# A hybrid decoder layer on one core: the expert loop's down matrices requested from a second engine's DMA queue

## The chip, the cores and the metric

The kernel runs on one core of one Trainium2 chip. The metric is the device time of one execution in microseconds (us), as a median of three runs. The profile is one further execution on the chip.

## What is computed

One layer of a decoder trunk over 256 tokens of width 2048, all in float32. Two gated token mixers come first, then a mixture of experts, then a gated per-layer embedding and a norm. The change touches the mixture of experts only:

```python
def expert_block(args):                      # R rows routed to one expert
    xr, e = args
    return (jax.nn.silu(xr @ w_gate[e]) * (xr @ w_up[e])) @ w_down[e]

# N_EXPERTS = 32, D = 2048, F = D_EXPERT = 512, each token goes to 2 experts
# w_gate, w_up: (32, 2048, 512)   w_down: (32, 512, 2048)
```

Each of the three matrices of one expert has 4 MiB, so the 32 experts have 96 matrices and some 403 MB, and every one is read from HBM once.

## The kernel before

The kernel is written by hand, engine by engine, with semaphores; no scheduler orders it. The mixers run first, to about 741 us, then the experts in **passes**, then the per-layer part ("ple") from about 1664 us. A pass takes one expert's window of 32 token slots. The number of passes stands in a table that the kernel computes (`tab`, read with `value_load`); here it is 32, and pass n reads the weights of expert n for n below 31.

**TensorE** does in pass m, in this order (`expert`): the gate product out of the gate's slot, then `gate_done` rises; the eight `combine` products of the pass before; the up product out of the up's slot, then `up_done` rises; the turning of weights, the gathering and turning of the next window, folds; the down product out of the down's slot, then `down_done` rises. ScalarE and VectorE move the results between these.

**The slots.** From pass 2 on every kind of matrix has one slot of 4 MiB: the gate goes to `slot_e` (the upper half of `arena`), the up to `slot_b`, the down to `slot_c` (`hT_all`). A matrix of pass n may be requested only when the same product of pass n-1 has read the slot.

**The requests.** SyncE makes them all, in one loop for the passes 3 to 31 (L390 to L395): wait for `gate_done`, request gate n; wait for `up_done`, request up n; wait for `down_done`, request down n. The transfers of one queue are carried out in the order of their requests. After the loop SyncE requests the first three pieces of the per-layer weights at once (L402). Each transfer raises the semaphore of its slot (`e_in`, `b_in`, `c_in`) by 16 when it has landed, and TensorE waits for `m * 16`.

**GpSimd** does two operations in the whole kernel (L425 and L427, at 518 us) and nothing in the passes.

Line numbers of the profile: L336 is the request of a gate, L339 of an up, L342 of a down; L1571 is the gate and the up product (told apart by their source, `arena` or `slot_b`), L1600 the combine, L1631 the down product; L1191 and L696 copy the down product's result out of PSUM.

Of the kernel before, what the change touches and what calls it, by code (L numbers as in the profile page):

```python
# [21 lines left out]
EXPERTS, GROUPS = 32, 4  # L22
# [16 lines left out]
PROJECT_AT = EXPERTS // 2  # L39
# [76 lines left out]
def build_layer(nc, x, pt, halves, ple_proj, learned, router, consts, masks, w_gate, w_up, w_down, g_final, out):  # L116
    with ExitStack() as ctx:
# [3 lines left out]
        def sem(name):  # L121
            return ctx.enter_context(nc.semaphore(name))
# [19 lines left out]
        def over(name, base, first, n, dt=F32R):  # L142

            return nc.alloc_sbuf_tensor_at(name, [P, n], dt, offset=base + 4 * first)
# [50 lines left out]
        slot_b = over("slot_b", ring_at[2], 0, 2 * HALF, F32)[:, :]  # L195
        slot_c = hT_all[:, :]
        slot_d, slot_e = arena[:, 0:8192], arena[:, 8192:16384]
# [36 lines left out]
        raw_in = [sem(f"raw_in{n}") for n in range(RING)]  # L234
        ple_in = [sem(f"ple_in{n}") for n in range(RING)]
        a_in, b_in, c_in, d_in, e_in = [sem(f"slot_{n}_in") for n in "abcde"]
        gate_done, up_done, down_done = sem("gate_done"), sem("up_done"), sem("down_done")
        x_in = [sem(f"x_in{c}") for c in range(4)]
        first_in = [sem(f"first_in{q}") for q in range(PER_HALF - 1)]
# [59 lines left out]
        def _(sp):  # L299
# [35 lines left out]
            def load_gate(e, slot, landed_in):  # L335
                sp.dma_start(slot, w_gate[one(e)].rearrange("e p f -> (e p) f")).then_inc(landed_in, 16)  # L336

            def load_up(e, slot, landed_in):
                sp.dma_start(slot, w_up[one(e)].rearrange("e p f -> (e p) f")).then_inc(landed_in, 16)  # L339

            def load_down(e, slot, landed_in):
                sp.dma_start(slot, w_down[one(e)].rearrange("e p f -> (e p) f")).then_inc(landed_in, 16)  # L342
# [44 lines left out]
            sp.wait_ge(s["tab_ready"], 1)  # L387
            passes = sp.value_load(tab[0:1, PASSES:PASSES + 1], min_val=EXPERTS, max_val=MAX_PASSES)

            with sp.Fori(3, passes) as n:  # L390
                e = sp.value_load(tab[0:1, bass.ds(n, 1)], min_val=0, max_val=EXPERTS - 1)
                sp.wait_ge(gate_done, n)
                load_gate(e, slot_e, e_in)
                sp.wait_ge(up_done, n)
                load_up(e, slot_b, b_in)  # L395
                sp.wait_ge(down_done, n)
                load_down(e, slot_c, c_in)
# [22 lines left out]
        @block.gpsimd  # L420
        def _(pool):
            tt, copy = nc.gpsimd.tensor_tensor, nc.gpsimd.tensor_copy

            pool.wait_ge(s["om_out"], 2)
            copy(om_hi[:, :], work[:, :]).then_inc(s["om_hi_out"], 1)  # L425
            pool.wait_ge(s["om_hi_out"], 1)
            tt(om_lo[:, :], work[:, :], om_hi[:, :].bitcast(F32), ALU.subtract).then_inc(s["om_done"], 1)  # L427


        @block.scalar  # L430
# [845 lines left out]
        def _(pe):  # L1276
# [274 lines left out]
            def dispatch(n):  # L1551

                pe.wait_ge(s["cols_ready"], n + 1)
                for t in range(TT):
                    for q in range(TILES):
                        ins = mm(mid[WIN * q:WIN * (q + 1), 512:1024], sel[:, t, :], x_t[t][:, 512 * q:512 * (q + 1)],  # L1556
                                 start=t == 0, stop=t == 1)
                ins.then_inc(s["xw_ready"], 1)

            def turn_window(n):  # L1560

                pe.wait_ge(s["xw_out"], n + 1)
                for b in range(4):
                    ins = nc.tensor.transpose(acc[0][:, P * b:P * (b + 1)], xw[:, P * b:P * (b + 1)], ident)  # L1564
                ins.then_inc(s["winT_ready"], 1)

            def half_hidden(bank, w):

                for k in range(DC):
                    rows = slice(WIN * (k % TILES), WIN * (k % TILES + 1))  # L1570
                    ins = mm(bank[rows, :], win[:, k, :], w[:, FE * k:FE * (k + 1)], start=k < TILES, stop=k >= DC - TILES)  # L1571
                return ins

            def folded(k):

                into = (mid[:, 0:FC * WIN], acc[1][:, 0:FC * WIN])[k]
                for c in range(FC):
                    ins = mm(into[:, WIN * c:WIN * (c + 1)], gu_sb[:, FE * k + P * c:FE * k + P * (c + 1)], fold,
                             start=True, stop=True)
                ins.then_inc(s["folded"], 1)  # L1580

            def turn_weights(m):

                pe.wait_ge(s["pair_ready"], m + 1)
                for t in range(TT):
                    ins = nc.tensor.transpose(mid[:, P * t:P * (t + 1)], sel_pair[:, t, :], ident)
                ins.then_inc(s["selT_ready"], 1)

            def combine(m, v):

                if v == 0:
                    pe.wait_ge(s["selT_out"], m + 1)
                if v < 2:
                    pe.wait_ge(s["rows_act"], m * 2 + (ROWS_FROM + v + 1))
                elif v < 4:
                    pe.wait_ge(s["rows_dve"], m * 2 + (ROWS_FROM + v - 1))
                if v >= 4:
                    pe.wait_ge(s["added"], m * 8 + (COUNTED + v - 3))
                n, t = v // 2, v % 2
                mm(big[:, 512 * (v % 4):512 * (v % 4 + 1)], sel_T[:, t, :], y_sb[:, 512 * n:512 * (n + 1)],  # L1600
                   start=True, stop=True).then_inc(s["filled"], 1)

            def expert(m, slots, landed_at, begin=False):

                (gate_in, w_g), (up_in, w_u), (down_in, w_d) = slots
                pe.wait_ge(s["win_ready"], m + 1)
                pe.wait_ge(gate_in, landed_at[0])
                half_hidden(acc[0], w_g).then_inc(gate_done, 1)
                if not begin:
                    for v in range(8):  # L1610
                        combine(m + (-1), v)
                pe.wait_ge(up_in, landed_at[1])
                if not begin:
                    pe.wait_ge(s["hid_ready"], m)
                half_hidden(acc[1], w_u).then_inc(up_done, 1)
                turn_weights(m)
                dispatch(m + 1)
                pe.wait_ge(s["selT_out"], m + 1)
                pe.wait_ge(s["gu_out"], m * 2 + 1)
                folded(0)  # L1620
                turn_window(m + 1)
                pe.wait_ge(s["gu_out"], m * 2 + 2)
                folded(1)
                pe.wait_ge(down_in, landed_at[2])
                pe.wait_ge(s["hid_ready"], m + 1)
                if not begin:
                    pe.wait_ge(s["added"], m * 8 + (COUNTED + -8))
                for n in range(4):
                    for c in range(FC):
                        rows = slice(WIN * c, WIN * (c + 1))  # L1630
                        ins = mm(big[rows, 512 * n:512 * (n + 1)], hid[:, c, :],  # L1631
                                 w_d[:, D * c + 512 * n:D * c + 512 * (n + 1)], start=True, stop=True)
                ins.then_inc(down_done, 1)
# [5 lines left out]
            pe.wait_ge(s["tab_ready"], 1)  # L1639
            passes = pe.value_load(tab[0:1, PASSES:PASSES + 1], min_val=EXPERTS, max_val=MAX_PASSES)  # L1640
            steady = ((e_in, slot_e), (b_in, slot_b), (c_in, slot_c))
            with pe.Fori(2, PROJECT_AT) as m:
                expert(m, steady, (m * 16, m * 16, m * 16))
            pe.wait_ge(s["rows_act"], 2 * PROJECT_AT + ROWS_FROM)
            pe.wait_ge(s["rows_dve"], 2 * PROJECT_AT + ROWS_FROM)
            for v in range(2, 8):
                project(v)
            pe.wait_ge(s["proj_out"], 8)
            with pe.Fori(PROJECT_AT, passes) as m:
                expert(m, steady, (m * 16, m * 16, m * 16))  # L1650
            for v in range(8):
                combine(passes + (-1), v)
                if v in (3, 5):
# [87 lines left out]
```

## Time and profile before

| what | us |
|---|---|
| median of three runs | 1768.47 |
| the three runs | 1767.42, 1768.47, 1771.31 |
| the profiled execution's own time | 1767.22 |
| span of the profile, first to last instruction | 1765.4 |
| TensorE busy in the span | 1620.4 (92%) |
| DMA waits on the chain that ended last | 35% of the span |

The span is 1.8 us shorter than the profiled execution's own time, which is 1.25 us under the median. TensorE's busy time counts pipelined matmuls with modelled ends, so it does not say that TensorE is at its peak. A wait that the profile puts down to a transfer ends when that transfer has landed.

### The profile page before, as it was taken

Reading aid. Unit: us, or ns where it says so; the run is one execution under the profiler, and the core shown is the slowest. Engines: PE = TensorE matmul, PEld = TensorE weight load, DVE = VectorE, ACT = ScalarE, POOL = GpSimd, SP = SyncE. Lnnn points to the kernel's source line nnn. Section 1 sums busy time; section 2 is a strip of 40 time slices with the busy share of each in tenths; the row PEclk is TensorE's granted clock in tenths of the full one; section 3 lists DMA queues with packets and bytes.
Section 4 is the critical chain, followed back from the end, with each engine's and each line's share of the span. In section 5 each row is a group of like instructions: output and inputs, shape, how many; then the busy total and the mean of one; then the engine's idle time right before and its main releaser. Section 6 shows DMA issues by size and latency. Waiting matters only on the chain.

```text
span 1765.4 us, 21502 instructions
## 1 busy us (share of the span) xinstructions
PE 1620.4 (92%) x8810; PEld 988.4 (56%) x8810; DVE 792.0 (45%) x1137; ACT 523.2 (30%) x753; POOL 7.6 (0%) x6
## 2 busy tenths in 40 slices
PE   8999999999999999999888888889798879788997
PEld 6888888888888888733233333233233333333586
DVE  5456676555554564444323232333232323232565
ACT  6553434445544344311111101111101011111364
POOL 0000000000010000000000000000000000000000
PEclk9999999999999999999899988999989899898999
DMA  8443444454455577499999999999999999999751
GB/s 345 172 173 143 170 164 172 162 191 150 184 197 213 192 276 325 167 433 432 430 433 432 431 433 431 432 432 430 433 431 431 433 431 431 432 431 431 326 195 67
DMA packets 27487, 556.93 MB, mean 315 GB/s; under 512 B 3120, under 2 KB 3504, under 8 KB 5808
## 3 DMA queue, kind: packets, MB, share of 16 engines
q1 hardware_dynamic: 27296, 556.21, 76.0%
q8 instruction: 36, 0.59, 0.1%
q14 instruction: 11, 0.09, 0.0%
q10 hardware_dynamic: 144, 0.04, 0.0%
HBM read 554.14 MB, written 2.10 MB: 315 GB/s over the span
## 4 chain that ended last, share of the span: by engine, by line
PE 62%; DMA 35%; ACT 1%; DVE 1%; issue 1%; SPq 0%; DVEq 0%; ACTq 0%
DMA arena<-in_w_gate 34%; PE acc L1356 12%; PE acc L1358 12%; PE acc L1357 12%; PE acc L1571 10%; PE big L1600 2%; PE big L1631 2%; PE big L1404 2%; PE big L1356 2%; PE big L1357 2%; PE big L1358 2%; DMA hT_all<-in_w_down 1%; PE mid L1556 1%; PE big L1530 1%; PE mid L1338 0%
## 5 line engine op out<-in xcount | busy, mean ns | idle before, releaser
L842 DVE TENSOR_TENSOR bite_lo<-ring,bite_hi 128x1024 fp32r<-128x1024 f32 x239 | 293.8, 1245 | 211.7 <-ACT bite_hi L474 210.9
L474 ACT ACTIVATE bite_hi<-ring 128x1024 fp32r<-128x1024 f32 x239 | 252.5, 1060 | 287.4 <-PE acc L1358 287.3
L1356 PE MATMUL acc<-bite_hi,hT_hi 128*128 128x512 f32 x832 | 328.5, 395 | 4.1 <-ACT arena L554 1.6
L1358 PE MATMUL acc<-bite_lo,hT_hi 128*128 128x512 f32 x832 | 324.5, 390 | 0.0
L1357 PE MATMUL acc<-bite_hi,hT_lo 128*128 128x512 f32 x832 | 324.5, 390 | 0.0
L1199 DVE TENSOR_TENSOR ring<-ring,big 128x512 f32<-128x512 f32 x248 | 170.4, 688 | 256.3 <-PE big L1600 256.3
L1571 PE MATMUL acc<-arena,small 128*32 128x512 f32 x1024 | 155.7, 765 | 100.1 <-DMA arena<-in_w_gate 97.9
L1600 PE MATMUL big<-work,small 128*128 128x512 f32 x512 | 228.6, 599 | 0.7 <-ACT work L696 0.7
L1356 PEld LDWEIGHTS acc<-bite_hi,hT_hi 128*128 128x128 f32 x832 | 156.6, 188 | 38.4 <-DVE bite_lo L842 4.6
L1358 PEld LDWEIGHTS acc<-bite_lo,hT_hi 128*128 128x128 f32 x832 | 156.6, 188 | 32.9
L1357 PEld LDWEIGHTS acc<-bite_hi,hT_lo 128*128 128x128 f32 x832 | 156.8, 188 | 31.2
L1600 PEld LDWEIGHTS big<-work,small 128*128 128x128 f32 x512 | 94.5, 190 | 134.8 <-issue 132.9
L1571 PEld LDWEIGHTS acc<-arena,small 128*32 128x32 f32 x1024 | 37.5, 135 | 216.1 <-DMA arena<-in_w_gate 121.5
L1631 PE MATMUL big<-hT_all,small 128*32 128x512 f32 x960 | 129.4, 688 | 18.4 <-DVE small L1185 12.6
L1571 PE MATMUL acc<-slot_b,small 128*32 128x512 f32 x992 | 112.9, 595 | 0.0
L679 ACT ACTIVATE small<-acc 128x512 f32<-128x512 f32 x32 | 19.2, 599 | 313.9 <-PE acc L1571 313.9
L1191 DVE COPY work<-big 128x512 f32<-128x512 f32 x64 | 41.2, 686 | 147.6 <-PE big L1631 147.6
L696 ACT ACTIVATE work<-big 128x512 f32<-128x512 f32 x64 | 34.7, 594 | 188.1 <-PE big L1631 188.1
L674 ACT ACTIVATE small<-acc 128x512 f32<-128x512 f32 x32 | 19.1, 597 | 222.6 <-PE acc L1571 222.6
L1631 PEld LDWEIGHTS big<-hT_all,small 128*32 128x32 f32 x960 | 33.2, 123 | 90.7 <-issue 90.7
L1571 PEld LDWEIGHTS acc<-slot_b,small 128*32 128x32 f32 x992 | 29.4, 109 | 78.8 <-issue 78.8
L1147 DVE TENSOR_TENSOR small<-acc,lrn 128x512 f32<-128x512 f32 x33 | 22.8, 692 | 94.5 <-PE acc L1564 94.5
(276 smaller groups left out, 1429.3 us busy)
## 6 DMA issues: line engine op xcount, KB each, us to landing
arena<-in_w_gate SPq DMA_DIRECT2D x31, 4096.0 KB, 23.1
ring<-in_halves SPq DMA_DIRECT2D x60, 2048.0 KB, 7.8
slot_b<-in_w_up SPq DMA_DIRECT2D x30, 4096.0 KB, 22.5
hT_all<-in_w_down SPq DMA_DIRECT2D x30, 4096.0 KB, 23.0
arena<-in_halves SPq DMA_DIRECT2D x6, 2048.0 KB, 8.1
arena<-in_w_up SPq DMA_DIRECT2D x1, 4096.0 KB, 17.9
slot_a<-in_w_down SPq DMA_DIRECT2D x1, 4096.0 KB, 12.0
slot_b<-in_w_gate SPq DMA_DIRECT2D x1, 4096.0 KB, 12.3
```

Of the source, the lines that this page charges most:

```text
L474: nc.scalar.activation(bite_hi[:, BITE * buf:BITE * (buf + 1)], src, ACT.Copy).then_inc(hi_ready, 1)
L696: nc.scalar.activation(y_sb[:, 512 * k:512 * (k + 1)], big[:, 512 * k:512 * (k + 1)], ACT.Copy).then_inc(s["rows_act"], 1)
L842: tt(bite_lo[:, at], ring[g // PER_HALF % RING][:, quarter:quarter + BITE], bite_hi[:, at].bitcast(F32), ALU.subtract).then_inc(lo_ready, 1)
L1191: nc.vector.tensor_copy(y_sb[:, 512 * k:512 * (k + 1)], big[:, 512 * k:512 * (k + 1)])\
L1199: tt(ys, x_t[v % 2][:, w] if first else ys, big[:, 512 * (v % 4):512 * (v % 4 + 1)], ALU.add)\
L1356: mm(dst, x_hi, y_hi, start=start, stop=False)
L1357: mm(dst, x_lo, y_hi, start=False, stop=False)
L1358: return mm(dst, x_hi, y_lo, start=False, stop=stop)
L1404: ins = mm(big[:, P * m:P * (m + 1)], k_h[:, h, P * b:P * (b + 1)], q_h[:, h, P * b:P * (b + 1)], start=True, stop=True)
L1571: ins = mm(bank[rows, :], win[:, k, :], w[:, FE * k:FE * (k + 1)], start=k < TILES, stop=k >= DC - TILES)
L1600: mm(big[:, 512 * (v % 4):512 * (v % 4 + 1)], sel_T[:, t, :], y_sb[:, 512 * n:512 * (n + 1)], start=True, stop=True).then_inc(s["filled"], 1)
L1631: ins = mm(big[rows, 512 * n:512 * (n + 1)], hid[:, c, :], w_d[:, D * c + 512 * n:D * c + 512 * (n + 1)], start=True, stop=True)
```

## The change

SyncE's loop is split in two. For the passes 3 to 30 it requests gates and ups alone, with the expert's number taken from the loop's counter rather than from the table. The passes from 31 on go as before, from the table, all three on SyncE. GpSimd gets a loop over the passes 3 to 30 that waits for `down_done` and requests the down matrix into the same slot, with a semaphore of its own, `c_pool_in`. TensorE's two loops become one pass written out and three loops, since the downs of the passes 3 to 30 are waited for on `c_pool_in` and counted from the third pass. No transfer is added or removed, no slot changes, and the products are the same.

```diff
+        c_pool_in = sem("slot_c_pool_in")
@@ SyncE
-            with sp.Fori(3, passes) as n:
+            with sp.Fori(3, EXPERTS - 1) as n:
+                sp.wait_ge(gate_done, n)
+                load_gate(n, slot_e, e_in)
+                sp.wait_ge(up_done, n)
+                load_up(n, slot_b, b_in)
+            with sp.Fori(EXPERTS - 1, passes) as n:
                 e = sp.value_load(tab[0:1, bass.ds(n, 1)], min_val=0, max_val=EXPERTS - 1)
                 sp.wait_ge(gate_done, n)
                 load_gate(e, slot_e, e_in)
@@ GpSimd
+            with pool.Fori(3, EXPERTS - 1) as n:
+                pool.wait_ge(down_done, n)
+                pool.dma_start(slot_c, w_down[bass.ds(n, 1)].rearrange("e p f -> (e p) f")).then_inc(c_pool_in, 16)
@@ TensorE
-            with pe.Fori(2, PROJECT_AT) as m:
-                expert(m, steady, (m * 16, m * 16, m * 16))
+            by_pool = (steady[0], steady[1], (c_pool_in, slot_c))
+            expert(2, steady, (32, 32, 32))
+            with pe.Fori(3, PROJECT_AT) as m:
+                expert(m, by_pool, (m * 16, m * 16, m * 16 + (-32)))
@@
-            with pe.Fori(PROJECT_AT, passes) as m:
-                expert(m, steady, (m * 16, m * 16, m * 16))
+            with pe.Fori(PROJECT_AT, EXPERTS - 1) as m:
+                expert(m, by_pool, (m * 16, m * 16, m * 16 + (-32)))
+            with pe.Fori(EXPERTS - 1, passes) as m:
+                expert(m, steady, (m * 16, m * 16, m * 16 + (-16 * (EXPERTS - 4))))
```

SyncE's queue from the loop on, before; DMA rows are requests and the names in brackets are the semaphores that they wait for:

```order
L390 UNCONDITIONAL_BRANCH
L390 ISA
L391 TENSOR_LOAD tab
L391 ISA x2
L336 ISA [waits gate_done]
L336 DMA arena<-in_w_gate 128x8192
L339 DMA slot_b<-in_w_up 128x8192 [waits up_done]
L342 DMA hT_all<-in_w_down 128x8192 [waits down_done]
L390 REGISTER_ALU
L390 COMPARE_AND_BRANCH
```

SyncE's queue at the same place in the changed kernel, where the lines are some numbers higher:

```order
L391 UNCONDITIONAL_BRANCH
L337 ISA [waits gate_done]
L337 DMA arena<-in_w_gate 128x8192
L340 DMA slot_b<-in_w_up 128x8192 [waits up_done]
L391 REGISTER_ALU
L391 COMPARE_AND_BRANCH
L396 UNCONDITIONAL_BRANCH
L396 ISA
L397 TENSOR_LOAD tab
L397 ISA x2
L337 ISA [waits gate_done]
L337 DMA arena<-in_w_gate 128x8192
```

GpSimd's queue in the changed kernel, from its two old operations on:

```order
L431 CAST om_hi<-work 128x2048 [waits om_out]
L433 ISA
L433 TENSOR_TENSOR om_lo<-work,om_hi 128x2048 [waits om_hi_out]
L435 UNCONDITIONAL_BRANCH
L437 ISA [waits down_done]
L437 DMA hT_all<-in_w_down 128x8192
L435 REGISTER_ALU
L435 COMPARE_AND_BRANCH
```

The down request and its wait have left SyncE's loop and stand alone in GpSimd's; SyncE's first loop no longer reads the table.

## Rows read from the trace of the kernel before

**Rows 1.** The page: busy tenths in 40 slices of 44 us, and DMA rate.
```profile
PE   8999999999999999999888888889798879788997
...
DMA  8443444454455577499999999999999999999751
GB/s 345 172 173 143 170 164 172 162 191 150 184 197 213 192 276 325 167 433 432 430 433 432 431 433 431 432 432 430 433 431 431 433 431 431 432 431 431 326 195 67
```

**Rows 2.** Stretches: start:end, length, busy of each engine, granted clock, DMA share, GB/s.
```profile
840.00:1626.00 786.00, 672.36 (x4078) 248.87 (x4074) 249.01 (x487) 96.20 (x196) 0.00 (x0) 0.92 1.00 432
...
1134.40:1139.40 5.00, 5.00 (x28) 1.14 (x32) 0.00 (x0) 0.00 (x0) 0.00 (x0) 0.51 1.00 433
```

**Rows 3.** DMA from 900 to 1500 us: rate in 40 slices, packets, landing.
```profile
GB/s 437 424 435 435 428 435 430 433 435 426 433 435 428 433 437 426 433 437 424 435 434 427 433 430 435 430 430 435 430 430 433 430 433 430 437 428 435 430 430 433
DMA packets 8885, 259.03 MB, mean 432 GB/s; under 512 B 979, under 2 KB 979, under 8 KB 979
...
hT_all<-in_w_down SPq DMA_DIRECT2D x20, 4096.0 KB, 23.0
```

**Rows 4.** Waits: engine, line, releaser: us in total, times, longest.
```profile
PE acc L1571 <- DMA arena<-in_w_gate: 97.9, 26, 6.0
...
PE big L1631 <- DMA hT_all<-in_w_down: 5.8, 8, 0.7
```

**Rows 5.** Timeline, SyncE's requests of 817 to 847 us: start, length, instruction.
```profile
817.44 0.33 SPq L342 DMA_DIRECT2D hT_all<-in_w_down  x1
821.02 0.34 SPq L336 DMA_DIRECT2D arena<-in_w_gate  x1
831.52 0.33 SPq L339 DMA_DIRECT2D slot_b<-in_w_up  x1
840.24 0.33 SPq L342 DMA_DIRECT2D hT_all<-in_w_down  x1
```

**Rows 6.** Timeline around a gate that was waited for; idle before it in brackets.
```profile
1128.40 0.33 SPq L342 DMA_DIRECT2D hT_all<-in_w_down  x1
...
1128.41 1.29 DVE L1191 COPY work<-big 128x512 f32<-128x512 f32 x2 [4.10 <-PE big L1631]
...
1134.34 6.08 PE L1571 MATMUL acc<-arena,small 128*32 128x512 f32 x32 [5.99 <-DMA arena<-in_w_gate]
```

**Rows 7.** Timeline, TensorE and SyncE in the last two passes.
```profile
1604.58 0.33 SPq L336 DMA_DIRECT2D arena<-in_w_gate  x1
...
1625.65 0.33 SPq L342 DMA_DIRECT2D hT_all<-in_w_down  x1
...
1629.89 5.34 PE L1571 MATMUL acc<-arena,small 128*32 128x512 f32 x32 [4.30 <-DMA arena<-in_w_gate]
...
1650.95 5.34 PE L1631 MATMUL big<-hT_all,small 128*32 128x512 f32 x32 [0.57 <-DVE small L1185]
```

**Rows 8.** DMA from 1625 to 1680 us: issue, KB, us to landing.
```profile
hT_all<-in_w_down SPq DMA_DIRECT2D x1, 4096.0 KB, 23.6
```

**Rows 9.** Small transfers of the start, on two queues.
```profile
0.71 0.41 ACTq L517 DMA_DIRECT2D lrn<-in_learned  x1
0.72 0.39 SPq L304 DMA_DIRECT2D cst<-in_consts  x1
...
cst<-in_consts SPq DMA_DIRECT2D x1, 64.0 KB, 2.0
lrn<-in_learned ACTq DMA_DIRECT2D x1, 40.5 KB, 2.2
```

**Rows 10.** Timeline, TensorE's first product of its second loop (pass 16).
```profile
1200.14 3.64 PE L1571 MATMUL acc<-arena,small 128*32 128x512 f32 x32 [1.45 <-ACT proj_all L650]
```

**Rows 11.** GpSimd's own two operations: busy, mean ns of one.
```profile
L427 POOL TENSOR_TENSOR om_lo<-work,om_hi 128x2048 fp32r<-128x2048 f32 x1 | 5.5, 5464 | 0.1
```

## The prediction, made before the changed kernel ran

> **What bounds the kernel now.** I read the slices of the page first [rows 1]. From the 18th slice on, about 741 us, the DMA line stands at 9 and the rate at 430 to 433 GB/s up to 1626 us, while TensorE has gaps. The stretch of 840 to 1626 us has a DMA share of 1.00 at 432 GB/s, and TensorE's granted clock is 0.92 [rows 2]. Then the waits [rows 4]: TensorE waits 97.9 us in 26 places for a gate matrix, 5.8 us for a down, and for no up. So in the passes the DMA engines are the bound, and the question is whether the change makes them faster, or lets them run dry.
>
> A matrix of 4096 KB is 4.19 MB, at 432 GB/s **9.7 us**; a pass has three, **29.1 us**. The request of down 3 stands at 817.44 and that of down 31 at 1625.65 us [rows 5, 7]: 808.2 us for 28 passes, 28.9 each. That is the transfers' pace. TensorE alone is faster: 817.44, 821.02, 831.52, 840.24 us are down, gate, up and down done in a pass without a wait for a matrix [rows 5], so 3.6 + 10.5 + 8.7 = **22.8 us**. After a long wait it is slower: the gate product that waited 5.99 us took 6.08 us at a granted clock of 0.51 (1.2 GHz) [rows 2, 6], where a warm one takes 3.6.
>
> A request lands after some 23 us [rows 3]. A transfer's own part is 9.7, and the small transfers that had nothing ahead of them took 2.0 to 2.2 us in all [rows 9], of which I take 1.8 as fixed. So when SyncE makes a request, some 23 - 9.7 - 1.8 = 11.5 us of older transfers are still to be moved. That is the reserve: a request may come 11 us later before the DMA engines stand still.
>
> **The change part by part.**
>
> *SyncE's loop.* It loses 28 down requests of 0.33 us and 28 table reads. Both lay in SyncE's own waits: the order of its waits (gate, up, down) is the order in which TensorE ends the products, so no request stood behind a foreign wait. In rows 6 the down request and the copy of the down product start within 0.01 us of each other. Gain: nothing.
>
> *TensorE's loops.* One pass written out and one more loop, that is two more loop entries. The first product of the second loop had been idle for 1.45 us, and that until ScalarE's `proj_all`, not for the loop [rows 10]; any microsecond there falls into the 3.8 us (97.9 / 26) that TensorE waits for the gate anyway, or into the reserve. Cost: nothing; without that cover a few us once.
>
> *The down on a queue of its own.* Here the order of the transfers can change. Before, the down waits its turn behind gate and up. Now two queues ask the same 16 DMA engines. The only place where two queues of this trace start together is the first microsecond: 64 KB on SyncE's and 40.5 KB on ScalarE's, requested 0.01 us apart, landed after 2.0 and 2.2 us [rows 9]. So neither waited for the whole of the other, and I take **half and half** as long as both have work. I work a pass out with that, from the request of a down at 0, in the cycle that repeats:
>
> - At 0 the up has 6.9 us of work left, the down 9.7, the gate has landed. TensorE does the gate, done at 3.6, and the next gate is queued behind the up.
> - At half rate the up is through at 13.8 and lands at 15.6. TensorE was ready for it at 3.6 + 6.9 = 10.5 (the 10.5 us from gate to up less a 3.6 us product), so it now waits **for the up**. At the lower clock the up product takes 5, done at 20.5. The next up is queued.
> - The down has 2.8 left at 13.8 and is through at 19.4, beside the gate. It lands at 21.2. TensorE wants it 5.1 after the up product (8.7 less 3.6), at 25.6. Down done at 20.5 + 8.7 = 29.2.
> - The gate has 6.9 left at 19.4, is through at 26.3, lands at 28.1. At 29.1 the next up has 6.9 left: the same state.
>
> So the pass is 29.1 us, and the least work in the queues is 26.3 - 20.5 = **5.8 us**, just before the up request. Less reserve than 11.5, but never dry. The sum over 28 passes is nothing: the same bytes at the same 432 GB/s.
>
> *GpSimd's lag.* No row shows a transfer requested by GpSimd. From below it is as fast as SyncE, 0.33 us; from above I take the longest that GpSimd was busy with one instruction, 5.5 us [rows 11]. I take 0 to 2 us, since two whole small transfers took 2.0 and 2.2 [rows 9]. The cycle has 25.6 - 21.2 = **4.4 us** between the down's landing and its use, so 2 us cost nothing, and 5.5 would cost (below).
>
> At each of these requests VectorE starts its two copies out of PSUM, 1.29 us [rows 6]. The Trainium skill, "SBUF — State Buffer", in its box on the "DVE blocks DMA" trap, says that a DMA from GpSimd has its descriptors written by GpSimd's cores, which VectorE can lock out of SBUF's shared port in certain modes. By that rule the lag grows by those 1.3 us at most; 2 + 1.3 is under 4.4, so the time would still not change. No run here shows it yet.
>
> *The end.* Gate 31 was waited for until 1629.89, and the last down product ended at 1650.95 + 5.34 = 1656.3 us [rows 7]. Down 31 landed at 1625.65 + 23.6 = 1649.3 [rows 7, 8]. However the order of the others changes, the 93 matrices from gate 1 on still end at 1649.3, and the last product can't end before 1649.3 + 5.3 = 1654.6: a gain of at most 1.7 us. On the other side, the down products now end later beside the transfers. Before, 11.5 us of other work were left when a down was done; in the cycle above 6.9 are, 4.6 us later. That puts the end of down 30 at 1625.65 + 4.6 = 1630.3, and a warm pass of 22.8 ends at 1653: the transfers still decide. If the downs get all of the engines, gate and up come a whole down later, the end of down 30 is at some 1625.65 + 9.7 = 1635.4, and 22.8 (24 with one cold product) more are 1658 to 1659.4: +3 us. I take +0.5, near the middle of -1.7 and +3.
>
> Sum against the profiled execution: 1767.2 + 0 + 0.5 = 1767.7; the median of the runs is 1.25 higher, so **1769.0 us**. Its own range is -1.7 to +3: 1766.8 to 1771.5.
>
> **The rivals.**
>
> *The rate itself changes* (either sign). Two queues might close the small dips in the rate, or add some. The slices of rows 3 go from 424 to 437 GB/s around 432. At 437 the 808 us become 799, -9 us: 1759.5. At 435, -5.6 us: 1763. At 424, +15 us: 1784. For a gain: there are dips. Against: the DMA share is already 1.00 [rows 2], and the slices that differ are 15 us long, so part of it is where a slice cuts a packet.
>
> *The down starves* (slower). If GpSimd's queue gets less than its half, the down comes last of the three. It must be used 29.1 - 3.7 - 1.8 = 23.6 us after its request; its 9.7 us fit into that only with a share over 9.7 / 23.6 = **0.41**. Below that TensorE waits for each down with the gate and the up already landed, and the DMA engines have nothing to do from the down's last byte to the next request: 1.8 + 3.7 warm, or 1.8 + 5.3 after the wait. That is 5.5 to 7.1 us a pass, 28 times: +154 to +199 us, **1922 to 1967**. Before 840 us nothing of it would be seen. For it: the packets are large now (8885 packets less 979 small ones for 259 MB are 32.8 KB each [rows 3]), and if GpSimd's were 4 KB and the engines alternated packet by packet, its share would be 1/9. Against: the two small transfers of rows 9.
>
> The Trainium skill, "DMA: Bandwidth & Descriptors", section "Queues, rings and completion order", says that each DMA engine goes round the queues that have work and drains one whole packet of several descriptors from a queue before it switches. By that rule the shares go by packet size: equal sizes give the cycle above, larger ones for GpSimd a down that lands sooner, and both keep 1769; only smaller ones give 1922 and more. The rows of before show sizes for SyncE's queue alone.
>
> *GpSimd is late.* With a lag of 5.5 us and half shares the down lands at 5.5 + 19.4 + 1.8 = 26.7 and its product ends at 32: a pass of 30.4 to 31.3, +1.3 to +2.2 us, 28 times: +36 to +62, **1805 to 1830**. It decides from 4.4 us on.
>
> *It does not do what it says*: the engines carry the transfers out one after the other whatever the queue. Then the order stays, or the down goes in front of an up; the passes stay at 29.1 us, 1768 to 1771.
>
> **How the numbers follow.** A measurement of this kernel tells a difference of about 0.2%, 3.5 us, from none. Equal shares or larger, small lag, no change of rate (with the case that nothing happens): 0.54, all within 0.2%. Rate up: 0.12, faster. Rate down: 0.15, slower. The down starves: 0.11, slower. GpSimd late: 0.08, slower. So faster 0.12, same 0.54, slower 0.34. The range leaves out the starved and the late down, 0.19, and holds the rates: 1760 to 1786. The likeliest case alone is 1766.8 to 1771.5.
>
> **What would show it.** Right: DMA share 1.00 and 432 GB/s from 840 to 1626 us; the waits for the gate mostly gone and waits of some 5 us for `slot_b` in their place; downs landing in some 21 us, gates and ups in 22 to 24; down requests 29 us apart. Larger share: downs landing in 12 to 15. Starved: waits at L1631, downs landing over 24 us, DMA share 0.8 to 0.85. Late: a gap of over 4 us between `down_done` and the first byte. Wrong altogether: a rate other than 432 with the share at 1.00, or a time of passes other than 28.9.

## The result, and the profile after

The changed kernel is slower: 1786.1 us, median of 6 runs (1781.7 to 1792.5), beside 1769.8 for the kernel before, a ratio of 1.0102 with a 95% interval of 1.0087 to 1.0118. I had forecast 1769.0, no change that can be measured, in a range that ended at 1786.

The page of the changed kernel: the DMA rate and the queues (packets, MB, share of 16 engines), the chain by line, and the landings.

```profile
GB/s 339 176 165 148 181 141 188 141 188 188 160 217 192 237 283 240 263 407 418 432 432 425 430 425 433 432 430 347 428 410 425 425 425 425 428 426 422 302 199 72
...
q1 hardware_dynamic: 23264, 438.77, 59.6%
q0 software_dynamic: 4032, 117.44, 15.7%
...
DMA hT_all<-in_w_down 34%; PE acc L1366 12%; PE acc L1368 12%; PE acc L1367 12%; PE big L1641 10%; PE acc L1581 2%; PE big L1610 2%; PE big L1414 2%; PE big L1366 2%; PE big L1368 1%; PE big L1367 1%; PE mid L1566 1%; PE big L1540 1%; PE mid L1348 0%; PE mid L1313 0%
...
arena<-in_w_gate SPq DMA_DIRECT2D x31, 4096.0 KB, 21.6
...
slot_b<-in_w_up SPq DMA_DIRECT2D x30, 4096.0 KB, 22.5
hT_all<-in_w_down POOLq DMA_DIRECT2D x28, 4096.0 KB, 23.1
```

The rate, which stood at 430 to 433 [rows 1], has one deep slice of 347, one of 410, and is at 422 to 428 in most of the later ones. GpSimd's 28 transfers are on a queue of their own, in packets of the same 32 KB (117.44 MB in 28 x 128 pieces and 28 x 16 small ones). The chain of the end now runs through the downs; it ran through the gates.

TensorE's waits for matrices, against [rows 4]:

```profile
PE big L1641 <- DMA hT_all<-in_w_down: 138.5, 27, 6.5
```

There is no wait for a gate or an up any more; all 27 are for a down, 5.1 us each. (L1641 is the down product, L1581 gate and up, L1641's request is L437 on GpSimd.) One pass in the timeline, TensorE's products and GpSimd's request:

```profile
909.40 3.61 PE L1581 MATMUL acc<-arena,small 128*32 128x512 f32 x32
910.26 0.53 POOL L437 DMA_DIRECT2D hT_all<-in_w_down  x1 [29.45 <-PE big L1641]
...
920.00 3.64 PE L1581 MATMUL acc<-slot_b,small 128*32 128x512 f32 x32
...
933.21 6.58 PE L1641 MATMUL big<-hT_all,small 128*32 128x512 f32 x32 [5.05 <-DMA hT_all<-in_w_down]
939.62 3.61 PE L1581 MATMUL acc<-arena,small 128*32 128x512 f32 x32
...
940.47 0.53 POOL L437 DMA_DIRECT2D hT_all<-in_w_down  x1 [29.68 <-PE big L1641]
```

I call this a closed way, since each step waits for the one before it and the last starts the first again: request at 910.26, landed and begun at 933.21 (22.95 us), product until 939.8 (6.6 us, where a warm one takes 3.6), next request at 940.47 (0.7 us). Sum: 30.2 us, over the 29.1 us of the three transfers. Over the 28 passes the down requests go from 822.14 to 1657.11 us: 29.8 each, where they were 28.9, or 26.8 us more in all. 9.6 us of them are in one pass, the one from 1203.74 to 1242.19 us. Behind the last down request 133.5 us are left to the end of the span, where there were 139.7: down 31 now lands 14.7 us after its request instead of 23.6, and TensorE alone decides from there.

The stretches, changed kernel, with the columns of [rows 2]; the last figures are the granted clock, the DMA share and the rate:

```profile
1020.00:1140.00 120.00, 97.86 (x608) 36.78 (x612) 36.84 (x72) 13.72 (x28) 2.13 (x4) 0.90 1.00 430
1140.00:1260.00 120.00, 107.36 (x620) 40.57 (x612) 36.72 (x72) 16.98 (x34) 2.13 (x4) 0.90 0.95 399
1260.00:1380.00 120.00, 98.44 (x600) 36.36 (x600) 36.98 (x73) 13.72 (x28) 2.12 (x4) 0.87 0.99 420
1380.00:1500.00 120.00, 98.03 (x600) 36.33 (x600) 36.86 (x72) 13.72 (x28) 2.13 (x4) 0.86 1.00 425
...
1200.00:1220.00 20.00, 17.04 (x76) 5.97 (x68) 2.31 (x7) 4.34 (x8) 0.53 (x1) 0.95 0.79 334
```

And the same 20 us of the kernel before:

```profile
1200.00:1220.00 20.00, 19.29 (x126) 7.95 (x130) 6.89 (x11) 2.34 (x5) 0.00 (x0) 1.00 1.00 429
```

At 1204.57 us TensorE begins the last six projections of the per-layer part, between the passes 15 and 16. They hold back the gate product of pass 16 until 1216.56. The kernel before does the same at 1188.15 and its DMA engines do not stop; here they do.

Other losses of this execution are not of the change: a routing product at 752.79 ran at half clock and took 3.64 instead of 1.92 us, and from 764 us on SyncE's requests were 4.2 us later than in the kernel before, ahead of anything that the change touches. The same kernel with its loops split and all requests on SyncE, the first experiment below, begins as late (its first down request comes at 821.12 us) and loses nothing by it. The profiled execution took 1792.3 us, 6 us over the median.

### The profile page after: what moved, and what is told of

Same layout as the page of the kernel before. It is cut to its first block, busy times and chain, and to the rows that moved or that the text cites. A ratio compares the mean times of both kernels' runs of the same rounds, so it can differ in the third digit from the quotient of the medians.

```text
span 1790.6 us, 21553 instructions
## 1 busy us (share of the span) xinstructions
PE 1621.8 (91%) x8810; PEld 990.5 (55%) x8810; DVE 792.1 (44%) x1137; ACT 523.2 (29%) x753; POOL 22.6 (1%) x34
## 3 DMA queue, kind: packets, MB, share of 16 engines
q0 software_dynamic: 4032, 117.44, 15.7%
## 4 chain that ended last, share of the span: by engine, by line
PE 61%; DMA 35%; issue 2%; ACT 1%; DVE 1%; POOLq 0%; SPq 0%; DVEq 0%; ACTq 0%
DMA hT_all<-in_w_down 34%; PE acc L1366 12%; PE acc L1368 12%; PE acc L1367 12%; PE big L1641 10%; PE acc L1581 2%; PE big L1610 2%; PE big L1414 2%; PE big L1366 2%; PE big L1368 1%; PE big L1367 1%; PE mid L1566 1%; PE big L1540 1%; PE mid L1348 0%; PE mid L1313 0%
## 5 line engine op out<-in xcount | busy, mean ns | idle before, releaser
L1641 PE MATMUL big<-hT_all,small 128*32 128x512 f32 x960 | 171.6, 880 | 140.0 <-DMA hT_all<-in_w_down 138.5
L1641 PEld LDWEIGHTS big<-hT_all,small 128*32 128x32 f32 x960 | 39.4, 154 | 247.5 <-issue 247.5
L1581 PE MATMUL acc<-arena,small 128*32 128x512 f32 x1024 | 116.8, 598 | 2.2 <-ACT proj_all L660 1.5
L1581 PE MATMUL acc<-slot_b,small 128*32 128x512 f32 x992 | 112.9, 595 | 0.0
L689 ACT ACTIVATE small<-acc 128x512 f32<-128x512 f32 x32 | 19.2, 599 | 313.9 <-PE acc L1581 313.9
L1581 PEld LDWEIGHTS acc<-arena,small 128*32 128x32 f32 x1024 | 32.4, 111 | 81.7 <-issue 80.5
L1581 PEld LDWEIGHTS acc<-slot_b,small 128*32 128x32 f32 x992 | 29.4, 109 | 78.8 <-issue 78.8
L1566 PE MATMUL mid<-xtok,small 128*32 128x512 f32 x528 | 65.2, 612 | 1.0 <-DVE small L1120 1.0
## 6 DMA issues: line engine op xcount, KB each, us to landing
hT_all<-in_w_down POOLq DMA_DIRECT2D x28, 4096.0 KB, 23.1
arena<-in_w_up SPq DMA_DIRECT2D x1, 4096.0 KB, 17.8
```

The lines of the kernel that those rows point to most:

```text
L1641: ins = mm(big[rows, 512 * n:512 * (n + 1)], hid[:, c, :], w_d[:, D * c + 512 * n:D * c + 512 * (n + 1)], start=True, stop=True)
```

## The experiments

I had three theories. **A:** two queues share the DMA engines half and half, so a down takes twice as long; its way closes the pass and no reserve is left. **B:** GpSimd's queue itself is slow. **C:** the new loops cost it. Each group of runs has its own runs of the kernel before: 1767.9 us for the first four, 1769.3 for the next four, 1768.9 for the last four.

### The same loops, the downs on SyncE

```diff
             with sp.Fori(3, EXPERTS - 1) as n:
                 ...
                 load_up(n, slot_b, b_in)
+                sp.wait_ge(down_done, n)
+                load_down(n, slot_c, c_pool_in)
-            with pool.Fori(3, EXPERTS - 1) as n:
-                ...
```

> The changed kernel, but with the down matrices of the passes 3 to 30 requested by SyncE again, behind gate and up in the same loop; the split loops, the numbers from the loop's counter and the second semaphore stay. Theory A (two queues share the DMA engines, so the down lands late and is waited for) and theory B (GpSimd's own queue is slow) both expect the time of before: 1769, within 3 us, with waits for the gate and none for the down. Theory C (the new loops of TensorE and SyncE cost it) expects 1780 or more.

Measured: 1769.9 us, ratio 1.0006 (0.9995 to 1.0016), 432 GB/s at a share of 1.00 in all stretches from 840 to 1626 us, gates waited for 26 times. The loops, the direct numbers and the second semaphore cost nothing that can be measured (the interval ends at 0.16%); C falls.

### The downs on ScalarE's queue

```diff
             def rows_out(m, request=False):
                 act.wait_ge(down_done, m + 1)
+                if request:
+                    act.dma_start(slot_c, w_down[bass.ds(m + 1, 1)]...).then_inc(c_pool_in, 16)
                 ...
```

GpSimd's loop is gone, and ScalarE's passes 2 to 29 are the ones that request.

> The down matrices of the passes 3 to 30 requested by ScalarE on its own queue, right behind its wait for down_done. Theory A, in its plain form (a second queue of any kind halves the down's rate): the down lands some 21 to 23 us after its request, TensorE waits for it and not for the gate, 1778 to 1788. Theory B (GpSimd's queue itself: a lag of 2 us and packets of 1254 ns against 1221): 1769 to 1773. If only the sum of both counts, it lands at 21 and the time is in between, 1770 to 1778.

Measured: 1778.5 us, ratio 1.0047 (1.0030 to 1.0064). The waits and the landings, downs on ScalarE's queue:

```profile
PE big L1642 <- DMA hT_all<-in_w_down: 126.8, 27, 5.4
...
hT_all<-in_w_down ACTq DMA_DIRECT2D x20, 4096.0 KB, 23.3
```

A second queue does it, whichever it is: same landing, same waits, over half of the loss. What GpSimd adds is at the start of the request. ScalarE's came at 851.42, 0.2 us after the product's end (844.74 + 6.48); GpSimd's came at 849.94, 0.7 us after it (844.27 + 4.98). On a closed way half a microsecond is paid in each of the 28 passes: up to 14 us, against the 9 us that lie between the two kernels (ratios 1.0098, below, and 1.0047). The size fits; it was not tried by itself.

### All three matrices on GpSimd's queue

```diff
+            for n in range(3, EXPERTS - 1):
+                pool.wait_ge(gate_done, n)
+                pool.dma_start(slot_e, w_gate[n:n + 1]...).then_inc(e_pool_in, 16)
+                pool.wait_ge(up_done, n)
+                pool.dma_start(slot_b, w_up[n:n + 1]...).then_inc(b_pool_in, 16)
                 pool.wait_ge(down_done, n)
                 ...
```

SyncE's loop begins at pass 31, and TensorE waits for the two new semaphores.

> Gates, ups and downs of the passes 3 to 30 all requested by GpSimd, written out one by one, in SyncE's old order on one queue. Theory A: one queue, so order and reserve are as before, landings of 23 to 25 us, waits at the gate, 1769 to 1774; GpSimd's lag is hidden. Theory B: the packets take 1254 ns instead of 1221, 2.7% on 808 us, that is +22 us: 1791, with the DMA rate at 420 GB/s or less.

Measured: 1774.3 us, ratio 1.0031 (1.0021 to 1.0042). From 900 to 1500 us:

```profile
DMA packets 8888, 259.03 MB, mean 432 GB/s; under 512 B 982, under 2 KB 982, under 8 KB 982
## 3 DMA queue, kind: packets, MB, share of 16 engines
q0 software_dynamic: 8886, 259.00, 100.3%
```

Through one queue GpSimd's transfers go at the same 432 GB/s as SyncE's [rows 3]. So its packets are not slow in themselves. The 1254 ns that I had read for them in the changed kernel are not the price of sharing either: in the kernel with its clock held (below), where two queues share as well, they take 1.22 us (32.6% of 16 x 600 us for 2560 packets of 32 KB). What makes the mean longer is told in the part on the prediction. B falls as the main cause. 0.3% stay open: the profiled execution took 1769.8 us, the shortest of the ten, so its trace, at 432 GB/s from 840 to 1626 us, cannot show where the other ones lost time.

### The down requested 3 us later

```diff
                 pool.wait_ge(down_done, n)
+                pool.wait_ge(gate_done, n + 1)
```

> The changed kernel, with one more wait ahead of GpSimd's request: it also waits for the gate product of the same pass, some 3.3 us after the down product. Theory A says that the down's way (request, landing, product, next request) closes the pass with nothing to spare, so 3.0 to 3.5 us a pass are paid 28 times: +85 to +98 us on 1786, 1870 to 1885, and a DMA share near 0.9 in the passes. If a reserve were left, as I forecast, it would cost nothing: 1786 to 1790.

Measured: 1919.0 us, ratio 1.0847 (1.0825 to 1.0869), 133 us over the changed kernel or 4.7 a pass. TensorE waits 278.7 us for downs and the DMA share is 0.83 to 0.89. The reserve of my forecast would have hidden this, and the kernel pays all of it and more: the request came 3.4 us later (4.1 us after the product's end instead of 0.7), and landings of 24.3 instead of 23.1 us add 1.2. Theory A has the sign and the kind; its size was too small, since I left the landing as it was.

### The changed kernel again, and without the six projections

The kernels without the projections leave out these products, ScalarE's copies of them and the waits for both, so that a part of their output is not the layer's.

```diff
-            for v in range(2, 8):
-                project(v)
-            pe.wait_ge(s["proj_out"], 8)
```

> The changed kernel once more (one blank line added), on the chip that also runs the others of this group, so that they can be compared with it: 1783 to 1790.

> The kernel before, leaving out the last six projection products (TensorE's project(2) to project(7)), their copies by ScalarE and the waits for them, between the passes 15 and 16; part of the output is then not the layer's. Both theories: the DMA engines set the passes and were never dry there, so nothing is gained: 1764 to 1769.

> The changed kernel with the same left out. Theory A (no reserve left, so the 13 us between two passes make the DMA engines dry from 1200 to 1260 us) expects some 9 us back: 1775 to 1779, and a DMA share of at least 0.98 in every stretch of 80 us. A theory in which the loss is spread evenly over the 28 passes (a slower rate) expects 1783 to 1787.

Measured: the changed kernel 1787.8 us, ratio 1.0098 (1.0079 to 1.0117); without the projections the kernel before 1768.4, 0.9995 (0.9983 to 1.0007), and the changed one 1777.2, 1.0054 (1.0035 to 1.0072). So some 13 us between two passes, in which no gate product is done, cost the kernel before nothing, and the changed kernel 10.6 us. Its stretch of 1180 to 1260 us, first with the projections and then without:

```profile
1180.00:1260.00 80.00, 71.48 (x404) 28.01 (x402) 24.38 (x45) 11.86 (x24) 1.06 (x2) 0.96 0.92 384
```

```profile
1180.00:1260.00 80.00, 67.19 (x430) 25.31 (x423) 23.82 (x49) 10.28 (x21) 1.59 (x3) 0.91 1.00 430
```

At 384 instead of 432 GB/s, these 80 us carry 9 us less of transfers. That is about half of the loss of 18.5 us.

### TensorE's clock held by products of no use

```diff
+                pe.wait_ge(s["hid_ready"], m + 1)
+                for _ in range(5 if slots[2][0] is c_pool_in else 0):
+                    mm(mid[:, 0:512], ident, x_t[0][:, 0:512], start=True, stop=True)
                 pe.wait_ge(down_in, landed_at[2])
-                pe.wait_ge(s["hid_ready"], m + 1)
```

> The changed kernel, with five 128x512 products of no use (0.89 us each, into a free PSUM bank) ahead of TensorE's wait for a down matrix, so that its clock does not fall there. Theory A with the clock in its loop (landing 23.1, then a down product at half clock of 5.8 instead of 3.6 us) expects the down product at 3.6 to 3.7 us, the way of a down at 27.5 to 28 us, under the 29.1 of the transfers, so a reserve builds up: 1769 to 1776. If the clock has no part in it, or only the rate counts, the time stays at 1784 or rises.

> The five products that hold the clock, and the last six projection products left out too, so that part of the output is not the layer's. If the clock in the down's way and the missing reserve between the passes 15 and 16 are the whole of the loss, both edits together bring the time of before: 1767 to 1771, DMA share 1.00 and 432 GB/s in all stretches. If a slower rate of two queues is a third part, 3 us or more remain: 1772 or higher.

Measured: 1776.7 us with the projections (0.7 over my range), ratio 1.0034 (1.0018 to 1.0051), and 1769.8 without them, 1.0002 (0.9989 to 1.0014). The down products (busy, mean ns of one) in the changed kernel and then in the one with the five products:

```profile
L1641 PE MATMUL big<-hT_all,small 128*32 128x512 f32 x960 | 171.6, 880 | 140.0 <-DMA hT_all<-in_w_down 138.5
```

```profile
L1644 PE MATMUL big<-hT_all,small 128*32 128x512 f32 x960 | 110.9, 603 | 15.2 <-DMA hT_all<-in_w_down 14.8 <-DVE small L1196 0.4
...
PE acc L1582 <- DMA slot_b<-in_w_up: 26.4, 12, 3.2
...
840.00:1180.00 340.00, 314.38 (x1853) 122.64 (x1856) 109.05 (x213) 39.40 (x80) 6.35 (x12) 0.99 1.00 432
1180.00:1260.00 80.00, 75.90 (x413) 30.61 (x406) 19.80 (x39) 11.86 (x24) 1.07 (x2) 0.98 0.89 369
1260.00:1626.00 366.00, 342.86 (x2020) 133.70 (x2022) 118.27 (x231) 42.84 (x87) 6.88 (x13) 0.99 1.00 432
```

With work in the wait the granted clock stays at 0.99 and a down product takes 3.64 us. A down lands here after 23.7 us, so its way is 23.7 + 3.6 + 0.7 = 28.0 us, less than the 29.1 of the transfers. The rate is back at 432. The waits nearly vanish: 14.8 us for downs and 26.4 us, in 12 places, for ups, where my forecast of the cycle had some 5 us for an up in every pass. What is left of the loss is one stretch, around the projections; with these gone too, the changed kernel runs as the kernel before (the interval ends at 0.14%, 2.5 us), so that nothing that can be measured is left for a third cause. More work on TensorE made this kernel 11 us faster.

### The sizes of the packets

```diff
-                pool.dma_start(slot_c, w_down[...]).then_inc(c_pool_in, 16)
+                pool.dma_start(slot_c, w_down[...], max_dma_last_dim=16384).then_inc(c_pool_in, 16)
```

The second of the two kernels has the same argument on SyncE's gates and ups instead.

> The changed kernel, with GpSimd's down requests cut into packets of 16 KB instead of 32 KB. If the DMA engines take one packet from each queue in turn, a down gets a third instead of a half: it lands 29 to 33 us after its request, always last, and the DMA engines are dry from its last byte to the next request, some 9 us: a pass of 36 to 38 us, 1960 to 2030. If they share by bytes or by time, nothing changes: 1784 to 1790.

> The changed kernel, with SyncE's gates and ups of the passes 3 to 30 in packets of 16 KB, the downs as they were. By turns packet by packet the down gets two thirds: it lands 17 to 19 us after its request, before TensorE needs it, so the waits move to the up or the gate, the clock is out of the down's way, and only the stretch between the passes 15 and 16 still costs: 1774 to 1780. By bytes or time: 1784 to 1790.

Measured: 1829.3 us, ratio 1.0337 (1.0318 to 1.0356), with GpSimd's packets halved, and 1786.0, 1.0097 (1.0082 to 1.0113), with SyncE's halved. Stretches in which both queues had work; packets, MB, share of the engines. The changed kernel from 886 to 900 us:

```profile
q0 software_dynamic: 94, 3.08, 51.1%
q1 hardware_dynamic: 93, 2.98, 49.5%
```

GpSimd's packets halved, 920 to 930 us:

```profile
q0 software_dynamic: 141, 2.31, 54.1%
q1 hardware_dynamic: 64, 2.10, 48.5%
```

SyncE's packets halved, 903 to 914 us:

```profile
q0 software_dynamic: 95, 3.11, 65.6%
q1 hardware_dynamic: 102, 1.67, 35.5%
```

Equal packets are taken one for one. With SyncE's halved they are still taken one for one, so a down gets 65% of the engines; it landed in 19.1 us and TensorE no longer waits for it but for the up (113.5 us) and the gate (18.3 us). Even so nothing was won: from 840 to 1626 us the rate is 420 to 424 GB/s at a share of 0.99 to 1.00. The size of the packets is not shown to be the cause. In the stretch above, where both queues had work, 4.78 MB in 11 us are 435 GB/s, and a packet of 16 KB took 0.61 us (35.5% of 16 x 11 us for 102), half of the 1.21 us of one of 32 KB. The way of the up, which lands after 24.5 us here, seems to have taken the place of the down's, and the engines ran short of work as in the changed kernel; that was not tried by itself. With GpSimd's halved, two were taken for one of SyncE's, and the share stayed near one half, so my third did not come about. The down's way is longer all the same: a landing of 23.9 us (median) where the changed kernel has 22.9 in the same stretch, and on average over the 28 passes 24.7 us from the request to the down product where it has 23.3. That is 1.4 us a pass, 39 of the 43 us more. The first expectation missed on both of its branches. 1786.0 lies in the range of the second one's other branch, sharing by bytes or by time, but by luck: the packets went by turns.

### The kernel before, with its clock held

```diff
                 pe.wait_ge(s["win_ready"], m + 1)
+                for _ in range(0 if begin else 3):
+                    mm(acc[0][:, :], ident, x_t[0][:, 0:512], start=True, stop=True)
                 pe.wait_ge(gate_in, landed_at[0])
```

> The kernel before, with three 128x512 products of no use (2.7 us) ahead of TensorE's wait for each gate. The passes are set by the transfers, so within them nothing is gained; after the last gate's landing the gate and the down product could run at 3.6 us instead of 5.3: 1 to 3.4 us, 1765 to 1768 beside 1769. If the products delay a gate anywhere that landed early, 1769 to 1771.

Measured: 1771.9 us, ratio 1.0015 (1.0005 to 1.0026). No gain, and just over the 1769 to 1771 of my forecast's worse case. From 840 to 1626 us the rate is 432 GB/s, but from 790 to 840 us it is 375 where the kernel before has 430. In the first passes TensorE sets the pace, so the products of no use should cost time there. Only a part of it is theirs for certain, since this execution was slower ahead of them too (395 GB/s instead of 416 from 741 to 790 us). No version beat the kernel before.

## Why the prediction was wrong

**Right.** What bounds the kernel: the DMA engines, at 432 GB/s, before and after. SyncE's and TensorE's new loops cost nothing (1.0006). The two queues share half and half: 94 packets to 93. The Trainium skill, "DMA: Bandwidth & Descriptors", section "Queues, rings and completion order", says that an engine goes round its queues packet by packet; the trace agrees where the packets are equal (94 to 93) and where SyncE's are halved (95 to 102), and where GpSimd's are halved (141 to 64) it agrees if two of the 16 KB pieces count as one packet. That there is a cycle in which a down lands in time and nothing is lost was right in part: the kernel with the five products has it, with TensorE's clock at 0.99. The changed kernel as it stands never waits for an up.

**The step that failed** is the bullet of the cycle in which the down "lands at 21.2" and TensorE "wants it 5.1 after the up product (8.7 less 3.6), at 25.6", and with it the margin of 4.4 us. The trace has a landing at 23.1 and a wait for the down in 27 of the 28 passes, 5.1 us each: there is no margin. Three terms of it:

- *The fixed part of a landing.* I took 1.8 us from transfers of 40 to 64 KB. Alone on the engines, a transfer of 2048 KB of this kernel landed in 7.8 us, of which 4.9 are its own at 432 GB/s, so 2.9 us are fixed; 4096 KB took 12.3, less 9.7 that is 2.6. 19.4 + 2.9 are 22.3; the trace shows 23.1, counted from the request. By the packets of the trace a down's first one starts 2.2 us after its request and its last one ends at 21.4 (medians of 28): 19.2 us of moving, near the 19.4 of the half rate, and 3.9 us around it, not 1.8. Beside a second queue the start itself comes later: alone it was 1.0 us after the request for the 2048 KB.
- *The clock.* I put the slow product at the up, where it hides behind the down's transfer. The later down made the wait fall on the down itself, and there the slow product (5.8 us, 880 ns for one) stands in the way of the next request. 23.1 + 5.8 + 0.7 = 29.6 us is above 29.1 (by the means of the 28 passes 23.3 + 5.8 + 0.7 = 29.8, which is the pace of the requests); with a warm product the same sum is 27.4. Holding the clock gave back 11.1 us of 18.5.
- *The reserve.* I compared it with an even pass only. Between the passes 15 and 16 TensorE is held for 13.4 us by the projections and the waits for copies [rows 10 is the end of it]. The 11.5 us of work in one queue and the 3.8 us that TensorE mostly waits for a gate had covered that (15.3 by the prediction's own terms). My cycle left the changed kernel 5.8 us; in the trace the engines run short even in plain passes: from 1451 to 1455 us, just after a down request and before the next gate's, the rate is 287 GB/s at a share of 0.84. Leaving the projections out gave back 10.6 us. Both terms overlap: 11.1 + 10.6 is more than 18.5, since a way that is shorter than the transfers also builds the reserve up again: with the clock held 7.4 us of loss were left, and leaving the projections out as well took that to 0.9.

**Where the time is.** The DMA engines' packets add it up. From 840 to 1626 us the kernel before never leaves one of its 16 engines without a packet, and a packet of 32 KB takes 1.21 to 1.22 us. In the changed kernel the gaps are worth 9.2 us of all 16 engines, and 308 of some 10,100 packets took over 1.3 us (3.1 at most), which is 8.6 us more; 78% of these came within 6 us after a down request. The sum is 17.8 us, near the loss of 18.5 us measured in the second group of runs. The long packets count as busy, which is why 420 to 430 GB/s can stand beside a share of 0.99 to 1.00. With the clock held and the projections gone there are no gaps and ten such packets, so sharing as such does not make them.

**The end** I had put at +0.5 us, in a range of -1.7 to +3. It gave back 6.2 us, 139.7 to 133.5 from the last down request on, since little was left in the queues at that request. With the 4.7 us of the late first down request (822.14 against 817.44) and the 26.8 us of the passes this makes the 25.2 us between the two profiled spans.

**GpSimd's lag** I had let go up to 4.4 us for free. There was no such margin: 0.5 us more than ScalarE's lag go with 9 us of time, and the 3.4 us of the late request cost 133.

**The rivals.** "GpSimd is late" had the mechanism, a closed way from landing to request, but its threshold was wrong: it is not at 4.4 us but at 0, so its price of 36 us and more and its 0.08 were both off. The sum itself had slips too. A product that ends at 32 makes a pass of 32 us and not of 31.3, 81 us and 1850 for the whole; and with the cold product of 5.3 us, which the wait brings, the threshold in its own terms is 29.1 - 21.2 - 5.3 = 2.6 us. "The down starves" was wrong in its condition: half of the engines is little enough. "The rate itself changes" did not happen: the 420 to 430 GB/s in the even passes of the changed kernel come from moments in which the engines run short, as the 432 with the clock held show. VectorE's copies at the request, for which I cited the Trainium skill's "SBUF — State Buffer", could not add more than the lag that the trace shows, 0.7 us to the start of the request, and a down on ScalarE's queue landed no sooner (23.3 us against 22.9).

## What to carry to other kernels

Where transfers bound a loop and each buffer is asked for again when it has been read, follow the way of one buffer round: request, landing, product, next request. In this kernel a transfer in the one queue waited its turn but then had all of the engines; on the second queue it moved at half speed from the start and landed when it would have landed anyway (23.1 us against 23.0), while it took half of the engines from the others. So the second queue handed out the reserve, and what stood beside the way before, a slow clock after a wait or a one-time job between two passes, was then on the way. Compare the reserve with the longest single hold-up in the loop, not with its mean pass.

## What the runs showed that I had not expected

- A kernel became 11 us faster by work of no use: five 128x512 products in TensorE's wait took the mean down matmul from 880 to 603 ns, at a granted clock of 0.99 instead of 0.86 to 0.91.
- A DMA share of 1.00 can hide a shortage of work: in the changed kernel 308 packets, most of them soon after a down request, took 1.3 to 3.1 us instead of 1.21, and all of that counts as busy. The rate of 425 instead of 432 GB/s shows it where the share does not.
- GpSimd's queue by itself carries 4 MiB loads at the same 432 GB/s as SyncE's, and 16 KB pieces of it were moved two for one of SyncE's 32 KB packets.
